# Token mixer of a two-layer encoder: eight heads as four groups of 32 partitions with three features each, and an output projection in three fp32r steps

**Profile.** The page is one execution under the profiler, slowest core; times in us unless marked ns, Lnnn a source line. Parts: engine busy times, 40 slices in busy tenths (PEclk is TensorE's granted clock), DMA queues, the critical chain, the costliest instruction groups (busy, mean ns, idle before and its releaser), DMA issues.

```text
span 1675.6 us, 27334 instructions
## 1 busy us (share of the span) xinstructions
PE 1636.7 (98%) x11133; PEld 1322.5 (79%) x11133; DVE 1093.7 (65%) x1116; ACT 924.2 (55%) x983; POOL 109.3 (7%) x161
## 2 busy tenths in 40 slices
PE   7999999999999999999999999999999999999997
PEld 6778989899999777898987777777777777777765
DVE  5255525455554316641636888888888888888897
ACT  2334533444433113452437777777778777777775
POOL 4000210020000000021003000000000000000110
PEclk9999999999999999989999999999999999999999
DMA  9633345255455963325537999999999999999991
GB/s 254 231 96 127 123 138 176 76 159 175 154 154 157 260 197 103 127 97 169 171 126 295 397 374 394 371 396 372 384 380 377 374 375 377 380 366 378 373 383 61
DMA packets 290142, 422.16 MB, mean 252 GB/s; under 512 B 25212, under 2 KB 179992, under 8 KB 290056
## 3 DMA queue, kind: packets, MB, share of 16 engines
q1 hardware_dynamic: 264352, 384.33, 66.7%
q10 hardware_dynamic: 18824, 18.95, 3.3%
q0 software_dynamic: 6880, 17.63, 2.9%
HBM read 390.41 MB, written 30.46 MB: 251 GB/s over the span
## 4 chain that ended last, share of the span: by engine, by line
PE 94%; DVE 2%; ACT 2%; DMA 1%; issue 1%; SPq 0%; DVEq 0%; ACTq 0%
PE ps L715 92%; ACT ring L1305 1%; PE ps L1216 1%; PE ps L1018 0%; DMA ring<-in_ffd_w_dram 0%; DVE ring L1901 0%; DMA ring<-in_x_sample_dram 0%; ACT low L1305 0%; PE ps L798 0%; PE ps L1181 0%; PE ps L1159 0%; PE ps L950 0%; ACT L1461 0%; ACT L1305 0%; PE ps L878 0%
## 5 line engine op out<-in xcount | busy, mean ns | idle before, releaser
L2172 DVE TENSOR_TENSOR w_lo<-ring,w_hi 128x2048 fp32r<-128x2048 f32 x264 | 603.3, 2290 | 84.0 <-ACT w_hi L1305 79.0
L1305 ACT ACTIVATE w_hi<-ring 128x2048 fp32r<-128x2048 f32 x264 | 505.6, 1917 | 130.0 <-PE ps L715 129.8
L715 PE MATMUL ps<-w_hi,hg_hi 128*96 128x512 f32 (+1 forms) x768 | 290.4, 378 | 1.6 <-DVE low L2239 1.6
L715 PE MATMUL ps<-w_hi,hg_lo 128*96 128x512 f32 (+1 forms) x768 | 288.7, 376 | 0.0
L715 PE MATMUL ps<-w_lo,hg_hi 128*96 128x512 f32 (+1 forms) x768 | 287.0, 374 | 0.0
L1739 DVE TENSOR_TENSOR dw_lo<-ring,dw_hi 128x2048 fp32r<-128x2048 f32 (+1 forms) x54 | 113.1, 2094 | 108.3 <-ACT dw_hi L1305 108.3
L715 PEld LDWEIGHTS ps<-w_hi,hg_hi 128*96 128x96 f32 x768 | 124.0, 161 | 46.0 <-DVE w_lo L2172 2.1
L715 PEld LDWEIGHTS ps<-w_hi,hg_lo 128*96 128x96 f32 x768 | 124.0, 161 | 45.0
L715 PEld LDWEIGHTS ps<-w_lo,hg_hi 128*96 128x96 f32 x768 | 124.3, 162 | 43.2
L1305 ACT ACTIVATE dw_hi<-ring 128x2048 fp32r<-128x2048 f32 (+1 forms) x54 | 94.6, 1752 | 111.6 <-PE ps L715 82.9
L715 PE MATMUL ps<-h_hi,dw_hi 128*128 128x288 f32 x480 | 143.3, 299 | 0.0
(11 more groups left out here) (322 smaller groups left out, 2539.7 us busy)
## 6 DMA issues: line engine op xcount, KB each, us to landing
ring<-in_moe_w_dram SPq DMA_DIRECT2D x264, 1024.0 KB, 7.7
ring<-in_ffd_w_dram SPq DMA_DIRECT2D x22, 1024.0 KB, 5.4
ring<-in_ffd_w_dram SPq DMA_DIRECT2D x16, 704.0 KB, 4.4
ring<-in_w_in_dram SPq DMA_DIRECT2D x14, 768.0 KB, 4.8
moe_in_rows<-low ACTq DMA_DIRECT2D x3, 3072.0 KB, 13.8
moe_out_rows<-low ACTq DMA_DIRECT2D x3, 3072.0 KB, 14.0
ring<-in_w_in_dram SPq DMA_DIRECT2D x8, 1024.0 KB, 8.0
ring<-in_xa_wk_dram SPq DMA_DIRECT2D x8, 1024.0 KB, 5.0
```

The costliest lines, as they stand in the source:

```text
L715: return nc.tensor.matmul(out, lhsT, rhs, start=first, stop=last)
L1305: return nc.scalar.activation(out, in_, func, **kw)
L2172: V.tensor_tensor(view(w_lo, off, SLOT), view(ring, moe_slot(u) * SLOT, SLOT), view(w_hi, off, SLOT).bitcast(F32), ALU.subtract).then_inc( ...
```

**Old kernel.**

| what | value |
|---|---|
| time, median of 3 runs | 1677.59 us (1672.2 to 1684.14) |
| the profiled execution's own time | 1677.22 us |
| its span | 1675.6 us |
| TensorE busy | 1636.7 us (98%), 11133 matmul records |
| VectorE busy | 1093.7 us (65%) |
| ScalarE busy | 924.2 us (55%) |
| chain that ended last | PE 94%, DVE 2%, ACT 2%, DMA 1%, issue 1% |
| mean granted TensorE clock | 0.986 of full speed |

**Computes.**

```python
for l in range(DEPTH):
    h = rms_norm(x, W['norm_mix'][l])
    gq, gk, gv, gr, ga, hq, hf, hi, hgate, rx, rgate = jnp.split(h @ W['w_in'][l], points, axis=-1)
    o_gla, sg = gla_mixer(gq, gk, gv, gr, ga, ...)      # 4 heads of 96 features, gate gr
    o_hg, sh = hgrn2_mixer(hq, hf, hi, hgate, ...)      # 4 heads of 96 features, gate hgate
    o_rg, sr, sc = rglru_mixer(rx, rgate, ...)          # 256 features
    x = x + jnp.concatenate([o_gla, o_hg, o_rg], axis=-1) @ W['w_out'][l]
    # then cross-attention into 256 memory tokens, then a dense (l = 0) or expert (l = 1) feed-forward
# both mixers end in: head_rms(o, onorm) * silu(gate); head_rms takes the mean square over the 96 features of a head
```

**Change tried.** A group of four heads now fills 128 partitions: head h stands on partitions 32h to 32h+31, and its 96 features on three tiles, feature 3p+a on partition p of tile a. The weights of the gates and the values are read with a column stride of three. Gate weights are loaded by halves of the contraction, so three gate tiles are accumulated in two visits. Head outputs take three times as many matmuls with a third of the width. The sum of squares of a head is three accumulating matmuls with a block matrix of ones for four heads at once. The output projection contracts over eight full tiles and is split into three fp32r steps; ScalarE and VectorE make the halves of its weights and of the mixer's output.

```diff
-                def gates():
-                    w_ = next_unit(KD, 192)
-                    for j in range(2):
-                        project("gate", w_, DV * j, DV, hT, T)
+                def gates_low():
+                    w_ = next_unit(4, 4 * DV)
+                    banks = [open_bank("gate", a) for a in range(3)]
+                    for a in range(3):
+                        for k in range(4):
+                            last_ = mm(ps[:, banks[a], 0:T], w_[:, k, a:4 * DV:3], hT[:, k, :], k == 0, False)
+                    last_.then_inc(gate_half, 1)
+                    return banks
+                def gates_high(banks, w_, a0, a1):
+                    for a in range(a0, a1):
+                        for k in range(4):
+                            last_ = mm(ps[:, banks[a], 0:T], w_[:, k, a:4 * DV:3], hT[:, 4 + k, :], False, k == 3)
+                        close_bank(last_)
...
                 level(l, 2)
-                gates()
+                gate_banks = gates_low()
                 level(l, 3)
-                gates()
+                w = next_unit(4, 4 * DV)
+                gates_high(gate_banks, w, 0, 2)
+                level(l, 4)
+                gates_high(gate_banks, w, 2, 3)
                 sum_values()
-                level(l, 4)
-                gates()
                 level(l, 5)
...
+                    for t, (t0, rows) in enumerate(TILES):
+                        for a in range(3):
+                            for h in range(4):
+                                c0 = DV * (4 * g + h)
+                                mm(ps[32 * h:32 * h + 32, 4 + a, t0:t0 + rows], v_tok[0:rows, t, c0 + a:c0 + DV:3],
+                                   a_full[0:rows, t, 2 * g + h // 2, h % 2, 0:rows], t == 0, False)
                     for c in range(NCH):
...
+                        for step in range(3):
+                            for h in range(4):
+                                a = (step + h % 2) % 3
+                                p0, pr = 64 * (h % 2), 2 * g + h // 2
+                                s = s_all[p0:p0 + 64, c, pr, a:DV:3] if c < 8 else s_init[p0:p0 + 64, pr, a:DV:3]
+                                last = mm(ps[32 * h:32 * h + 32, 4 + a, CH * c:CH * c + CH], s,
+                                          ql_t[p0:p0 + 64, pr, CH * c:CH * c + CH], False, c == NCH - 1)
+                    last.then_inc(o_ready, 1)
+                    kv_unit(12 + g, 1)
+                    pe.wait_ge(osq_ready, 2 * l + g + 1)
                     b = open_bank("oss")
-                    close_bank(mm(ps[0:DV, b, 0:T], ones[0:DV, 0:DV], osq[0:DV, h, :], True, True))
+                    for a in range(3):
+                        last = mm(ps[:, b, 0:T], same_head[:, :], osq[:, a, :], a == 0, a == 2)
+                    close_bank(last)
                 kv_unit(14, 2)
...
-                for d in range(KD):
-                    w = next_unit(10, P)
-                    b = open_bank("out")
-                    for h in range(HEADS):
-                        if d == 0:
-                            pe.wait_ge(mix_ready, HEADS * l + h + 1)
-                        mm(ps[:, b, 0:T], w[0:DV, h, :], o_t[0:DV, h, :], h == 0, False)
+                for i in range(4):
+                    wh, wl = next_split_unit(KD, 256)
                     for j in range(2):
-                        last = mm(ps[:, b, 0:T], w[:, 8 + j, :], la[:, j, :], False, j == 1)
-                    close_bank(last)
+                        b = open_bank("out")
+                        for n, k in enumerate((6, 7, 0, 1, 2, 3, 4, 5)):
+                            if i == j == 0 and n in (0, 2, 5):
+                                pe.wait_ge(mix_split, 3 * l + (0, 2, 5).index(n) + 1)
+                            last = split_mm(ps[:, b, 0:T], wh[:, k, P * j:P * j + P], wl[:, k, P * j:P * j + P],
+                                            o_hi[:, k, :], o_lo[:, k, :], n == 0, n == KD - 1)
+                        close_bank(last)
... ScalarE
-                gate_copy(0)
-                gate_copy(1)
                 level_exp(3)
+                gate_copy(3)
                 gate_copy(4)
-                gate_copy(5)
-                sum_copy()
                 level_exp(4)
                 act.wait_ge(memg_ready, l + 1)
                 f(mg_hi[:, :, :], memg[:, :, :], ACT.Copy).then_inc(mg_hi_done, 1)
-                gate_copy(6)
                 unit_hi()
-                gate_copy(7)
+                gate_copy(5)
+                sum_copy()
                 level_exp(5)
...
+                unit_hi()
+                f(o_hi[:, 6:8, :], la[:, :, :], ACT.Copy).then_inc(mix_hi, 1)
+                for g in range(2):
+                    act.wait_ge(mix_ready, 2 * l + g + 1)
+                    f(o_hi[:, 3 * g:3 * g + 3, :], o_t[:, 3 * g:3 * g + 3, :], ACT.Copy).then_inc(mix_hi, 1)
... VectorE
+                dve.wait_ge(mix_hi, 3 * l + 1)
+                V.tensor_tensor(o_lo[:, 6:8, :], la[:, :, :], o_hi[:, 6:8, :].bitcast(F32), ALU.subtract).then_inc(mix_split, 1)
+                dve.wait_ge(mix_ready, 2 * l + 2)
+                unit_lo()
+                for g in range(2):
+                    dve.wait_ge(mix_hi, 3 * l + g + 2)
+                    V.tensor_tensor(o_lo[:, 3 * g:3 * g + 3, :], o_t[:, 3 * g:3 * g + 3, :],
+                                    o_hi[:, 3 * g:3 * g + 3, :].bitcast(F32), ALU.subtract).then_inc(mix_split, 1)
+                unit_lo()
```

More of the change, by code:

```diff
@@ L73, in dense_units @@
         for key, a, b in (("in", RX, RX + 256), ("in", RGT, RGT + 256), ("in", HF, HF + 256),
-                          ("in", GR + 192, GA + RANK), ("in", HQ, HQ + 256),
+                          ("gate", 0, 0), ("gate", 0, 1), ("in", HQ, HQ + 256),
                           ("in", GV, GV + 192), ("in", GV + 192, GV + 384),
                           ("in", HI, HI + 192), ("in", HI + 192, HI + 384),
-                          ("in", GR, GR + 192), ("in", HGT, HGT + 192), ("in", HGT + 192, HGT + 384)):
+                          ("gate", 1, 0), ("gate", 1, 1)):
             units.append((key, l, a, b))
@@ L81, in dense_units @@
                 units.append((key, l, 256 * j, 256 * j + 256))
-        for d in range(KD):
-            units.append(("out", l, P * d, P * d + P))
-        for key in ("wq", "wo"):
+        for key in ("out", "wq", "wo"):
             for j in range(4):
@@ L101, in chunk_plan @@
         plan += [("rx", "A")] * 2 + [("rgt", "A")] * 2 + [("q", "A")] * 2 + [("k", "A")] * 2
[L102 to L103 removed]
+        plan += [("hf", "A")] * 2 + ([("mem", "A")] * 4 if l == 0 else []) + [("ga", "A")] + [("gate", "A")] * 3 + [("hq", "A")] * 2
+        plan += [("vp", "A"), ("v", "A"), ("v", "A")] * 4 + [("gate", "A")] * 3 + [("vs", "A")] * 2
         plan += [("kv", "A")] * 5
         plan += [("kdt", "A")] * 3 + [("kv", "A")] * 8
[L106 removed]
+        plan += [("oss", "A"), ("kv", "A"), ("oss", "A")] + [("kv", "A")] * 2
         plan += [("out", "V")] * 8
@@ L222, in layer_program @@
         v_tok = view(low, 0, 3, HEADS * DV)
-        o_t = view(low, 2304, HEADS, T)
+        o_t = view(low, 2304, 6, T)
+        ors = view(low, 4032, 2, T)
         a_comp = view(low, 2304, 2, 3, 4, CH)
         kd_tok = view(low, 2304 + 768, 3, 512)
-        gate = view(low, 4608, HEADS, T)
+        gate = view(low, 4608, 6, T)
+        same_head = view(low, 6336, P)
         la = view(low, 6912, 2, T)
@@ L266, in layer_program @@
         a_lo = over("a_lo", [P, 4, C], at["low"] + 4 * 8640)
+        o_hi = over("o_hi", [P, KD, T], at["ring"] + 4 * UP)
+        o_lo = over("o_lo", [P, KD, T], at["ring"] + 4 * (UP + 2304))
+        outw_hi = [over("outw_hi0", [P, SLOT], at["ring"] + 4 * (UP + 8960)), over("outw_hi1", [P, SLOT], at["ring"] + 4 * (UP + 11008))]
         h_hi = over("h_hi", [P, KD, T], at["low"])
@@ L358, in layer_program @@
         mix_ready = sem("mix_ready")
+        mix_hi = sem("mix_hi")
+        mix_split = sem("mix_split")
+        gate_half = sem("gate_half")
         sc_ready = sem("sc_ready")
@@ L432, in layer_program @@
                 tag, m = {RX: ("rx", 2), RGT: ("rgt", 2), HF: ("hf", 2), HQ: ("hq", 2)}.get(a, (None, 0))
[L433 to L437, removed]
+                if tag is None:
+                    tag, m = "v", 2
                 unit_last.append(last_of(tag, m))
+            elif key == "gate":
+                unit_last.append(last_of("gate", 3) if b else 0)
             elif key in ("wk", "wv"):
                 unit_last.append(last_of("kv", 2))
-            elif key == "out":
-                unit_last.append(last_of("out", 1))
-            elif key in ("wq", "wo"):
+            elif key in ("out", "wq", "wo"):
                 unit_last.append(last_of(key, 2))
@@ L453, in layer_program @@
         for n, (key, l, a, b) in enumerate(units):
-            total[n % DSLOTS] += 32 if key == "out" else 16
+            total[n % DSLOTS] += 48 if key == "out" else 16
```

(138 more changed lines are left out.)

21 lines of the change are left out of this document (13 added, 8 removed).

**Forecast.** TensorE was taken to set the time, busy for 98% of the span. Terms of 12.5 + 2 + 2 + 1.5 = 18 us per layer, 36 us in all, gave 1641 us, range 1620 to 1662.

**After the run.** Run time went down by 1.5%.

The changed kernel takes 1651.69 us (median; 1643.08 to 1654.92), the kernel before 1679.82 us beside it. The ratio is 0.9848, with a 95% interval of 0.9817 to 0.9878: 1.5% faster, some 28 us where 36 were forecast. The profiled execution after has a span of 1653.3 us, 22.3 us less than that of before; it was the slowest of four (1654.92 us), 3.2 us above their median.

A forecast was written before the change was run, and what follows sets the result against it.

The forecast's parts named there:

- Output projection: In each layer, 80 plain fp32 matmuls (38.99 us) become 192 fp32r matmuls (about 25 us); 12.5 us stay after a wait.
- allowed wait of 1.5 us for the halves: From last head output to split tiles, ScalarE and VectorE halves lengthen the chain; 1.5 us per layer allowed as new wait.
- Gates: Around the levels, 64 matmuls become 48, 8 us less per layer; about 6 us return as a wait, about 2 stay.
- Head outputs and norms: Per layer, head outputs gain an estimated 2 us through four column groups; norms go from 8 matmuls to 6, 1.5 us.
- feared way to the other side: Stride-three weight reads double each gate matmul's 0.50 us, adding 48 us, near 1690 us; slower by over 1% given 0.05.

**Why the prediction was right, and where 8 us of it went.**

The main cause of the gain is the output projection. It takes 27.0 and 26.8 us in the two layers instead of 38.6. With it set back to ten plain matmuls per tile, and all else as changed, the kernel took 1673.7 us, a ratio of 0.9998 (0.9970 to 1.0026) to the kernel before: without this stage the change gains nothing that the times show. What gates, head outputs and norms gained, 12 us in both layers by the profile, went into losses of some 13 us that the forecast didn't have. About half of these lie at the start of the kernel, in a wait that differs between kernels whose code is the same up to there, and the profiled execution was the slowest of four; so the split of the 8 us between 36 and 28 is known only roughly.

- **Output projection, forecast 12.5 us per layer, measured 11.6 and 11.9.** Right in mechanism, a little less in size: with the 0.70 us wait ahead of the stage it is 10.9 and 11.2, since 192 fp32r matmuls took 26.1 us and not 25. The gain has two parts of unlike size. Eight full tiles instead of ten, eight of which were filled to 96 of 128 rows, are the larger: with 64 plain matmuls the stage took 30.8 us, 7.8 us less than with 80. The three fp32r steps add only 3.8 and 4.1 us, less the new wait of 0.7 us. The allowed wait of 1.5 us for the halves came out as 0.70 us ahead of the stage and 0.87 us (layer 0) or 0.63 us (layer 1) within it.
- **Gates, forecast 2 us per layer net, measured 2.8 and 3.5.** The mechanism was right. Ahead of the levels 4.3 us were added (4 forecast). Between them 11.4 us of matmuls were taken out (12 forecast) and only 7.1 and 7.8 us came off: 4.2 and 3.5 us were lost, where 6 were forecast. Most of it is that the last level had to wait for VectorE for 3.17 us (layer 0) and 2.52 us (layer 1); the wait ahead of the memory keys grew from 1.10 and 1.73 to 1.72 and 2.11 us. With the split of the memory tokens moved one level earlier the first wait was gone in both layers, and the median fell to 1638.2 us.
- **Head outputs and norms, forecast 3.5 us per layer, measured 2.8 and 2.9 (with the 0.7 us wait in it).** Right in sum, but by luck, two misses that nearly cancel. The short matmuls in four column groups did far better than forecast: 72 records took 1.94 us where 24 of three times the width had taken 3.54. A pause of 3.4 us (layer 0) and 3.6 us (layer 1) in the first half, in which TensorE waited for no data, gave most of it back. With the memory values put into the middle of each half it fell to between 0.5 and 0.8 us.
- **Missed: the clock.** The matmuls of the memory keys began at half clock (granted 0.50 over the first 3.43 us) behind the two pauses, and this stage took 1.5 and 2.0 us longer. Without the first pause, in the run with the split moved, it began at a granted 1.00 and the loss was gone.
- **Missed: the start of the kernel.** In the profiled execution the query and key weights came 4.52 us late, and the 64 records behind that wait took 18.78 us instead of 15.68, at a granted clock of 0.50 for the first 3.3 us. The weight loads were still being issued when a 3 MB write of zeros went out; with that write moved behind the queries the wait was gone from the trace (1643.8 us, a ratio of 0.9820 against 0.9848, whose intervals overlap). Whether the change brought the wait on is open. Four more kernels with the same code up to there waited 0, 0.77, 0.99 and 5.96 us. The weight loads start 1.26 us later because they now wait for four loads of head-norm gains in place of two, but with these not waited for, 2.62 us of the wait remained. The zeros also went out 1.4 us earlier than in the profiled kernel before, because TensorE's first 16 records took 4.15 us there instead of 5.78; with the same code they took 5.57 us in another run, so this is not shown to come from the change. Of the kernel before one execution was profiled; whether it has this wait in others isn't known.
- **The feared way to the other side, 1690 us through slow reads of weights with a stride of three, didn't come.** A gate matmul with such weights took 0.51 us against 0.50 before.

So the terms of the sum held, 18 us per layer forecast and 17.2 and 18.3 us gained in the stages that it named, by the profile. Left out of it were the stages that the change leaves almost as they were: 6.4 us at the start, 1.5 and 2.0 us behind the levels and 3.0 us spread over the rest. They came to some 13 us in the profiled execution; in the medians, where the start varies from one execution to the next, 8 of the 36 us are missing.

**What to carry to other kernels.**

When matmuls are taken out from between pieces of a chain on another engine, count what that chain still has to do there; here moving 4 us of ScalarE and VectorE work one step earlier won back in each layer some 5 us by the profile, about what the gates had lost. Fill the contraction before making matmuls cheaper: ten partly filled steps to eight full ones gave 7.8 us per layer, the change of number format 3.1 and 3.4. And look at the whole timeline, the untouched stages too: a wait there can cost twice, as the 4.52 us at the start did: once as itself and once through the half clock behind it (3.1 us).

**What the runs showed of the hardware that was not expected.**

**TensorE seems to run out of instructions in a burst of short matmuls.** In the head outputs it ran 72 records in 1.94 us and 176 in 2.21 us, a weight load with each, and then stood still for 3.37 us with no semaphore to wait for. The DMA view of the changed kernel, from 198.0 to 198.5 us (queue, packets, MB, share), has one packet on the instruction queue in that pause (and there is none between 191 and 198 us):

```profile
q8 instruction: 1, 0.02, 11.5%
```

TensorE went on at 200.67 us, 2.2 to 2.7 us behind it. It was the same with the next pause (packet between 209.0 and 209.5, on again at 211.71), and, with the memory values put in between, with the one left there (packet between 201.0 and 201.5, on again at 203.60, 2.1 to 2.6 us behind it). With the burst broken in two, the pause fell to 0.78 us. That the packets are TensorE's own is inferred from this timing; the view doesn't name the engine, so this cause is the likeliest one and not shown. The Trainium skill, page "Runtime: NRT & Kernel Launch", section "Instruction fetch mechanics", says that an engine's instructions come in blocks of 16 KiB while it runs and that the cost of crossing a block is mostly hidden. The packet of 0.02 MB agrees with the first; if the pause is such a crossing, the 3.37 us do not agree with the second, and the measurement decides.

**A large write delays small loads on another queue.** Eight loads of 192 KB were issued from 13.6 to 30.2 us in one kernel and from 13.2 to 29.8 us in another. They came in time in the first, where a 3 MB write went out at 42.18 us, and 4.52 us late in the second, where it went out at 26.48 us; each is one profiled execution.

**Stride costs TensorE's weight loads little here.** A plain fp32 matmul of 288 columns whose weights are read with a stride of three elements took 0.51 us, against 0.50 us with contiguous weights of 96 columns and 0.49 us with contiguous weights of 128 (32 matmuls in 15.68 us). The weight load itself did get slower, 252 ns on average against 163 ns with the 96 and 190 ns with the 128 contiguous columns; it still fits beside the matmul's record, which takes some 255 ns, but barely.
